# RMS-norm weights applied row-wise with the per-token scale, and the two halves of the normed tokens taken straight from PSUM, in a hybrid decoder layer on eight cores

## The chip, the cores and the metric

One Trainium2 chip, all 8 cores. The time of an execution is device microseconds (us) of the slowest core. TensorE (PE) multiplies, VectorE (DVE), ScalarE (ACT) and GpSimd (POOL) do the elementwise work, and SyncE (SP) issues most transfers (DMAs). Each engine works through its own instructions in the order written; semaphores tie the engines together.

## The reference, cut to what matters

One layer: 16 meta tokens and 1024 tokens of width 1024 are normed, projected by `w_in`, and go through a sparse-attention branch and a gated-delta branch, which are merged and added to the residual. The change touches the first step alone.

```python
def rms_norm(x, w):
    xf = x.astype(jnp.float32)
    y = xf * lax.rsqrt(jnp.mean(xf * xf, axis=-1, keepdims=True) + EPS)
    return (y * w.astype(jnp.float32)).astype(x.dtype)

def hybrid_layer(x, rel_bias, norm_w, w_in, ...):
    h = rms_norm(x, norm_w)          # x: (1, 1040, 1024), norm_w: (1024,)
    p = h @ w_in.astype(x.dtype)     # w_in: (1024, 8792)
    ...
```

## The kernel before, in words

Every core takes 128 query tokens of its own, but norms all 1040 tokens of the history and projects the keys and values of all of them; so the eight programs are alike, and each reads the same weights from HBM.

**The norm stage** (`normed_tokens`) works on nine tiles of tokens in `TILE_ORDER`: the core's own 128 tokens first (position t=0), then the 16 meta tokens (t=1), then seven tiles of 128. For each tile ACT squares and sums the rows (L214), DVE makes the mean (L256), ACT its root (L219), DVE the reciprocal `rstd` (L262) and `xn = xt * rstd` (L272, tokens on partitions). PE transposes `xn` in eight blocks of 128x128 (L314), four to each of two PSUM banks; each such group of four is numbered m=2t and 2t+1 and uses `tr[m % 4]`. After that the feature dimension lies on the partitions, so the norm weights are one number for each partition and block: DVE multiplies the bank by `nwT` into an SBUF ring `h` (L287). ACT copies `h` rounded to fp32r into `h_high` (L242), and for the own tile and the last of the order also exactly into `h_own` (L240, L237). GpSimd subtracts: `h_low = h - h_high` (L206). A product with full accuracy is later made of three fp32r matmuls: high by high, high by low, low by high (`product`, L88, L89, L90).

**The order on each engine is written out by hand.** In loop round t, DVE makes `xn` of tile t, then `h` of tile t-1, then `rstd` of tile t+1 and the mean of tile t+2. ACT in its round t takes the root of tile t+1, squares tile t+2 and makes the high halves of tile t-1. In round 4 ACT also rounds the first feature weights (L246), and in round 5 DVE makes their low half (L298). PE transposes tile t after `xn` of it; after tile t=6 it runs the first projection fill, `("small", 0)` (`early_fills`), which needs the halves of the first five tiles and the weights' low half; then come the transposes of t=7 and t=8 and the fills `("qi", 0)` and `("qi", 1)` on `h_own` (L97). The rest of the program (`projections`, then `branches` and `merge`) follows in each queue. `Plan.fills` lists all projection fills in PE's order; ACT empties most of their banks.

**SP's queue**: tile 0 of x, the identity, tile 1, the 4 KB of norm weights, tiles 2 to 4, the first feature weights, tiles 5 to 8 (`xt` is a ring of `X_RING` = 6 tiles, so tiles 6, 7, 8 wait until `xn` of tiles 0, 1, 2 is made), two blocks of own weights of 1 MB, the other constants, and two more feature weights.

**GpSimd** after its 18 subtractions clears three small regions and then rounds and splits the feature weights one by one (`split`, L602 and L604).

Of the kernel before, what the change touches and what calls it, by code (L numbers as in the profile page):

```python
# [8 lines left out]
P = 128  # L9
D = 1024  # L10
# [5 lines left out]
NT = TP // P  # L16
# [126 lines left out]
class NormSpace:  # L143

    def __init__(self, rows, nc):
        sb = lambda name, shape: rows.enter_context(nc.sbuf_tensor(name, shape, F32))
        self.xt, self.xn, self.junk = sb("xt", [P, X_RING, D]), sb("xn", [P, 2, D]), sb("junk", [P, D])
        self.h, self.nwT, self.nw_rows = sb("h", [P, 4, 4, P]), sb("nwT", [P, KD]), sb("nw_rows", [KD, P])
        self.warm = sb("warm", [P, 1])
# [3 lines left out]
def normed_tokens(nc, keep, space, banks, x_hist, norm_w, const_tab, consts, h_high, h_low, h_own, weights, normed, early_fills):  # L153
# [4 lines left out]
    xt, xn, junk, h, nwT = space.xt, space.xn, space.junk, space.h, space.nwT  # L158
# [6 lines left out]
    nw_loaded, consts_in, warm_ready, nw_turned, nw_ready = (  # L165
        sem(n) for n in ("nw_loaded", "consts_in", "warm_ready", "nw_turned", "norm_w_ready"))
    nw_rows, warm = space.nw_rows, space.warm
    squared, mean_ready, root_ready, rstd_ready = (
        sem(n) for n in ("squared", "mean_ready", "root_ready", "rstd_ready"))
    scaled, turned, weighted = sem("scaled"), sem("turned"), normed.weighted  # L170
    high_ready, low_ready, own_ready = normed.high, normed.low, normed.own

    def place(m):

        t, g = TILE_ORDER[m // 2], m % 2
        c, n = tile_col(t), tile_rows(t)
        return (slice(None), slice(4 * g, 4 * g + 4), slice(c, c + n)), h[:, m % 4, :, 0:n]

    def on_sync(sp):
# [6 lines left out]
        load(0)  # L186
        sp.dma_start(consts[:, 0:P], const_tab[:, 0:P]).then_inc(consts_in, 16)
        load(1)
        sp.dma_start(nw_rows[:], norm_w.rearrange("l (k p) -> (l k) p", p=P)).then_inc(nw_loaded, 16)
# [11 lines left out]
    def on_gpsimd(pool):  # L201
        nc.gpsimd.memset(warm[:], 1.0).then_inc(warm_ready, 1)
        for m in range(2 * NT):
            at, src = place(m)
            pool.wait_ge(high_ready, m + 1)
            nc.gpsimd.tensor_tensor(h_low[at], src, h_high[at], ALU.subtract).then_inc(low_ready, 1)  # L206

    def on_scalar(act):
# [18 lines left out]
        for t in range(NT + 1):  # L227
# [4 lines left out]
            if t >= 1:  # L232
                for m in (2 * t - 2, 2 * t - 1):
                    at, src = place(m)
                    act.wait_ge(weighted, m + 1)
# [16 lines left out]
    def on_vector(dve):  # L252
# [12 lines left out]
        invert(0)  # L265
        for t in range(NT + 1):
            if t < NT:
                n = rows_of(t)
                dve.wait_ge(rstd_ready, t + 1)
                if t >= 2:  # L270
                    dve.wait_ge(turned, 2 * (t - 1))
                nc.vector.tensor_scalar(xn[:n, t % 2], xt[:n, t % X_RING], rstd[:n, t:t + 1], None,  # L272
                                        ALU.mult).then_inc(scaled, 1)
            if t == 0:
                dve.wait_ge(nw_turned, 1)
                nc.vector.tensor_copy(nwT[:], tr[3][:, 0, 0:KD]).then_inc(nw_ready, 1)
                average(1)
            if t == 1:
                dve.wait_ge(nw_ready, 1)
            if t >= 1:  # L280
                n = rows_of(t - 1)
                for g in range(2):
                    m = 2 * (t - 1) + g
                    dve.wait_ge(turned, m + 1)
                    if m >= 4:
                        dve.wait_ge(low_ready, m - 3)
                    nc.vector.tensor_tensor(  # L287
                        h[:, m % 4, :, 0:n], tr[m % 4][:, :, 0:n],
                        nwT[:, 4 * g:4 * g + 4].unsqueeze(2).to_broadcast([P, 4, n]),
                        ALU.mult).then_inc(weighted, 1)  # L290
# [9 lines left out]
    def on_tensor(pe):  # L300
        pe.wait_ge(consts_in, 16)
        pe.wait_ge(nw_loaded, 16)
        nc.tensor.transpose(tr[3][:, 0, 0:KD], nw_rows[:], ident[0:KD, 0:KD]).then_inc(nw_turned, 1)
        for t in range(NT):
            n = rows_of(t)
            pe.wait_ge(scaled, t + 1)
            if t == 1:
                pe.wait_ge(nw_ready, 1)
            for g in range(2):
                if 2 * t + g >= 4:  # L310
                    pe.wait_ge(weighted, 2 * t + g - 3)
# [107 lines left out]
class Normed:  # L419

    def __init__(self, nc, keep):
        sem = lambda n: keep.enter_context(nc.semaphore(n))
        self.weighted, self.high, self.low, self.own = (
            sem(n) for n in ("weighted", "high_ready", "low_ready", "own_ready"))
# [49 lines left out]
def projections(nc, keep, space, free, banks, normed, weights, saves, conv_w, a_log, dt_bias, mask_tab, consts, mask, h_high, h_low, h_own, decay,  # L474
# [59 lines left out]
    def on_sync(sp):  # L534
# [17 lines left out]
        sp.wait_ge(normed.weighted, 2 * NT)  # L552
# [43 lines left out]
    def on_gpsimd(pool):  # L596
# [19 lines left out]
        pool.wait_ge(normed.high, 2 * NT)  # L616
# [4 lines left out]
        split(1)  # L621
# [18 lines left out]
    def fill(pe, n):  # L640
# [9 lines left out]
        if what == "qi":  # L650
            pe.wait_ge(normed.own, 2)
            if n + plan.FIRST_BANK >= plan.BANKS:
                pe.wait_ge(normed.weighted, 2 * NT)
# [1406 lines left out]
```

## Time and profile before

| what | value |
|---|---|
| median of 2 runs | 645.65 us (636.94 and 654.36) |
| the profiled execution, its own time | 635.99 us |
| its span on the slowest core (core 7) | 634.5 us |
| spans of the eight cores | 624.7 to 634.5 us |
| PE, DVE, ACT, POOL busy | 598.6, 444.2, 295.1, 158.0 us |

The span runs from the first to the last instruction of a core; 1.5 us of the profiled time lie around it. The profile cuts the span into 40 slices of 15.9 us and gives the busy share of each engine in tenths. Everything that the change edits lies in the first 40 us.

### The profile page before, as it was taken

How to read it: one execution, taken by the hardware profiler on the slowest of the kernel's cores; microseconds unless marked ns; L12 is line 12 of the kernel's file. 1: busy time of each engine (PE TensorE's matmuls, PEld its weight loads, DVE VectorE, ACT ScalarE, POOL GpSimd, SP SyncE). 2: the span in 40 equal slices, each digit the busy share in tenths (PEclk: the TensorE clock that was granted, in tenths of full speed). 3: DMA queues.
4: the chain of work that ended last, by engine and by line, in shares of the span. 5: the costliest groups of instructions: out<-in, count | busy, mean ns of one | idle time of the engine just before them, and what ended most of it. 6: DMA issues, size and time to landing. Idle time of an engine off the chain costs nothing.

```text
span 634.5 us, 11223 instructions; the slowest of 8 cores (624.7 to 634.5 us)
## 1 busy us (share of the span) xinstructions
PE 598.6 (94%) x4471; PEld 540.1 (85%) x4471; DVE 444.2 (70%) x702; ACT 295.1 (47%) x627; POOL 158.0 (25%) x113
## 2 busy tenths in 40 slices
PE   3799999999999999999999999898889999989997
PEld 2698899999999999999999999787667787988643
DVE  3922569988985999889999999353367757555510
ACT  6636444766866631232223421325464955662500
POOL 2962218444442222323233371000004000000000
PEclk9999999999999999999999999989989989999999
DMA  8945049577487627954644468868841344475910
GB/s 216 289 106 151 1 78 301 153 208 205 156 232 222 182 88 136 240 146 130 157 145 138 144 217 224 243 183 229 182 110 30 85 105 109 109 251 177 339 50 33
DMA packets 125782, 103.03 MB, mean 162 GB/s; under 512 B 25012, under 2 KB 114316, under 8 KB 125660
## 3 DMA queue, kind: packets, MB, share of 16 engines
q1 hardware_dynamic: 108468, 82.04, 48.1%
q10 hardware_dynamic: 17264, 20.29, 9.4%
q8 instruction: 36, 0.59, 0.4%
q14 instruction: 14, 0.11, 0.1%
HBM read 80.04 MB, written 22.00 MB: 161 GB/s over the span
## 4 chain that ended last, share of the span: by engine, by line
PE 85%; ACT 6%; DMA 4%; SPq 2%; issue 1%; POOL 0%; DVE 0%; ACTq 0%; DVEq 0%
PE bank L88 14%; PE bank L90 14%; PE bank L89 14%; PE bank L97 14%; PE bank L1902 4%; PE bank L1353 3%; PE bank L709 3%; PE bank L1395 2%; PE bank L1382 2%; PE bank L1317 2%; PE bank L1402 2%; DMA branch_space<-in_band_tab 2%; PE bank L1481 2%; PE bank L1442 1%; PE bank L695 1%
## 5 line engine op out<-in xcount | busy, mean ns | idle before, releaser
L88 PE MATMUL bank<-h_high,w_high 128*128 128x352 f32 (+3 forms) x600 | 196.6, 328 | 0.0
L90 PE MATMUL bank<-h_high,w_low 128*128 128x352 f32 (+3 forms) x600 | 193.0, 322 | 0.0
L89 PE MATMUL bank<-h_low,w_high 128*128 128x352 f32 (+3 forms) x600 | 192.7, 321 | 0.0
L88 PEld LDWEIGHTS bank<-h_high,w_high 128*128 128x128 f32 (+1 forms) x600 | 112.5, 188 | 1.5 <-ACT early_free L764 1.0
L89 PEld LDWEIGHTS bank<-h_low,w_high 128*128 128x128 f32 (+1 forms) x600 | 112.5, 188 | 0.5
L90 PEld LDWEIGHTS bank<-h_high,w_low 128*128 128x128 f32 (+1 forms) x600 | 112.4, 187 | 0.2
L925 DVE SCALAR_TENSOR_TENSOR early_free<-early_free,cw 128x1040 f32<-128x1040 f32 x48 | 87.4, 1820 | 10.3 <-ACT early_free L802 9.1
L764 ACT ACTIVATE early_free<-bank 128x352 f32<-128x352 f32 (+3 forms) x77 | 32.4, 450 | 112.5 <-PE bank L90 98.2
L602 POOL CAST w_high<-w_raw 128x1024 fp32r<-128x1024 f32 x24 | 27.6, 1151 | 173.2 <-PE bank L90 167.6
L604 POOL TENSOR_TENSOR w_low<-w_raw,w_high 128x1024 fp32r<-128x1024 f32 x24 | 62.2, 2591 | 2.0
L97 PE MATMUL bank<-own_raw,h_own 128*128 128x256 f32 x256 | 60.4, 390 | 0.0
L97 PEld LDWEIGHTS bank<-own_raw,h_own 128*128 128x128 f32 x256 | 49.5, 196 | 8.2 <-issue 1.5
L764 ACT ACTIVATE stage<-bank 128x352 f32<-128x352 f32 (+2 forms) x34 | 14.9, 438 | 58.8 <-PE bank L90 49.7
L903 DVE MAX8 top<-score 128x8 f32<-128x1040 f32 x32 | 39.7, 1240 | 0.7
L905 DVE MATCH_REPLACE8 score<-top,score 128x1040 f32<-128x1040 f32 x32 | 39.2, 1226 | 0.0
L1278 POOL MEMSET branch_space<- 128x1024 f32 x7 | 6.7, 953 | 129.5 <-PE bank L1353 101.6
L971 DVE TENSOR_TENSOR early_free<-early_free 72x124 f32<-72x124 f32 (+15 forms) x31 | 32.6, 1050 | 1.1
L969 DVE TENSOR_TENSOR early_free<-early_free 72x124 f32<-72x124 f32 (+15 forms) x31 | 31.0, 1000 | 0.8
L1902 PE MATMUL bank<-branch_space 128*128 128x512 f32 x64 | 28.0, 593 | 0.5 <-ACT branch_space L1748 0.5
L1714 ACT ACTIVATE branch_space<-bank,out_weight 128x128 f32<-128x128 f32 x72 | 19.6, 390 | 18.8 <-PE bank L1395 18.7
L206 POOL TENSOR_TENSOR h_low<-h,h_high 128x512 fp32r<-128x512 f32 (+1 forms) x18 | 24.0, 1361 | 15.4 <-ACT h_high L242 15.4
L1902 PEld LDWEIGHTS bank<-branch_space 128*128 128x128 f32 x64 | 11.9, 190 | 14.6 <-issue 14.6
(232 smaller groups left out, 949.3 us busy)
## 6 DMA issues: line engine op xcount, KB each, us to landing
own_raw<-in_w_in SPq DMA_DIRECT2D x22, 1024.0 KB, 9.7
w_raw<-in_w_in SPq DMA_DIRECT2D x24, 512.0 KB, 7.5
y_dram<-early_free ACTq DMA_DIRECT2D x16, 576.0 KB, 4.0
branch_space<-y_dram SPq DMA_DIRECT2D x18, 512.0 KB, 5.5
early_free<-grow_dram SPq DMA_DIRECT2D x8, 576.0 KB, 6.1
U_dram<-early_free ACTq DMA_DIRECT2D x8, 576.0 KB, 4.1
xt<-in_x_hist SPq DMA_DIRECT2D x8, 512.0 KB, 7.6
branch_space<-U_dram SPq DMA_DIRECT2D x8, 512.0 KB, 7.5
```

The lines of the kernel that those rows point to most:

```text
L88: nc.tensor.matmul(out, w_high, x_high, start=(k == 0), stop=False)
L89: nc.tensor.matmul(out, w_high, x_low, start=False, stop=False)
L90: last = nc.tensor.matmul(out, w_low, x_high, start=False, stop=(k == len(ws) - 1))
L97: last = nc.tensor.matmul(out, w, x, start=(k == 0), stop=(k == len(ws) - 1))
L604: nc.gpsimd.tensor_tensor(low, raw_w, high, ALU.subtract).then_inc(w_low_ready, 1)
L764: nc.scalar.activation(dst, src, func).then_inc(read_act, 1)
L903: nc.vector.max(top8[:], score[:]).then_inc(step, 1)
L905: nc.vector.match_replace(score[:], top8[:], score[:], PICKED).then_inc(step, 1)
L925: nc.vector.scalar_tensor_tensor(dst, src, w, dst, ALU.mult, ALU.add).then_inc(conved, 1)
L969: nc.vector.tensor_tensor(product_of, factor, final, ALU.mult).then_inc(solved, 1)
L971: nc.vector.tensor_tensor(below, below, product_of, ALU.subtract).then_inc(solved, 1)
L1902: last = nc.tensor.matmul(out[:], ws[:, k], xs[:, k], start=(k == 0), stop=(k == KD - 1))
```

## The change

The norm weights are loaded as a row copied to all 128 partitions (512 KB written from a source of 4 KB), second in SP's queue. DVE multiplies a tile by its `rstd` and by those rows in one `scalar_tensor_tensor`, ahead of the transposes. The bank of the transposes then holds h itself: ACT reads `h_high` and `h_own` from it, and DVE, where it multiplied by `nwT`, now subtracts `h_low = bank - h_high`. That subtraction waits for ACT's high half of the same group. The transpose of the weights, `nwT`, the ring `h`, the semaphore `weighted` and GpSimd's 18 subtractions are gone. A bank is free for new transposes when its low half is made. GpSimd splits feature weight 1 as soon as weight 0 is split and weight 1 has landed, ahead of its three memsets; these still wait for the last low half.

```diff
-        self.h, self.nwT, self.nw_rows = sb("h", [P, 4, 4, P]), sb("nwT", [P, KD]), sb("nw_rows", [KD, P])
-        self.warm = sb("warm", [P, 1])
+        self.norm_w, self.warm = sb("norm_w_rows", [P, D]), sb("warm", [P, 1])
...
-        return (slice(None), slice(4 * g, 4 * g + 4), slice(c, c + n)), h[:, m % 4, :, 0:n]
+        return (slice(None), slice(4 * g, 4 * g + 4), slice(c, c + n)), tr[m % 4][:, :, 0:n]
...
         load(0)
+        sp.dma_start(norm_rows[:], norm_w.to_broadcast([P, D])).then_inc(nw_loaded, 16)
         sp.dma_start(consts[:, 0:P], const_tab[:, 0:P]).then_inc(consts_in, 16)
         load(1)
-        sp.dma_start(nw_rows[:], norm_w.rearrange("l (k p) -> (l k) p", p=P)).then_inc(nw_loaded, 16)
...
         nc.gpsimd.memset(warm[:], 1.0).then_inc(warm_ready, 1)
-        for m in range(2 * NT):
-            at, src = place(m)
-            pool.wait_ge(high_ready, m + 1)
-            nc.gpsimd.tensor_tensor(h_low[at], src, h_high[at], ALU.subtract).then_inc(low_ready, 1)
...
                 for m in (2 * t - 2, 2 * t - 1):
                     at, src = place(m)
-                    act.wait_ge(weighted, m + 1)
+                    act.wait_ge(turned, m + 1)
...
         invert(0)
+        dve.wait_ge(nw_loaded, 16)
         for t in range(NT + 1):
...
-                nc.vector.tensor_scalar(xn[:n, t % 2], xt[:n, t % X_RING], rstd[:n, t:t + 1], None,
-                                        ALU.mult).then_inc(scaled, 1)
+                nc.vector.scalar_tensor_tensor(xn[:n, t % 2], xt[:n, t % X_RING], rstd[:n, t:t + 1], norm_rows[:n],
+                                               ALU.mult, ALU.mult).then_inc(scaled, 1)
             if t == 0:
-                dve.wait_ge(nw_turned, 1)
-                nc.vector.tensor_copy(nwT[:], tr[3][:, 0, 0:KD]).then_inc(nw_ready, 1)
                 average(1)
-            if t == 1:
-                dve.wait_ge(nw_ready, 1)
             if t >= 1:
-                n = rows_of(t - 1)
-                for g in range(2):
-                    m = 2 * (t - 1) + g
-                    dve.wait_ge(turned, m + 1)
-                    if m >= 4:
-                        dve.wait_ge(low_ready, m - 3)
-                    nc.vector.tensor_tensor(
-                        h[:, m % 4, :, 0:n], tr[m % 4][:, :, 0:n],
-                        nwT[:, 4 * g:4 * g + 4].unsqueeze(2).to_broadcast([P, 4, n]),
-                        ALU.mult).then_inc(weighted, 1)
+                for m in (2 * t - 2, 2 * t - 1):
+                    at, src = place(m)
+                    dve.wait_ge(high_ready, m + 1)
+                    nc.vector.tensor_tensor(h_low[at], src, h_high[at], ALU.subtract).then_inc(low_ready, 1)
...
         pe.wait_ge(consts_in, 16)
-        pe.wait_ge(nw_loaded, 16)
-        nc.tensor.transpose(tr[3][:, 0, 0:KD], nw_rows[:], ident[0:KD, 0:KD]).then_inc(nw_turned, 1)
...
-            if t == 1:
-                pe.wait_ge(nw_ready, 1)
             for g in range(2):
                 if 2 * t + g >= 4:
-                    pe.wait_ge(weighted, 2 * t + g - 3)
+                    pe.wait_ge(low_ready, 2 * t + g - 3)
...
-        sp.wait_ge(normed.weighted, 2 * NT)
+        sp.wait_ge(normed.low, 2 * NT)
         sp.dma_start(cw_rows, conv_w[0].rearrange("k (f p) -> (k f) p", p=P)).then_inc(cw_loaded, 16)
...
-        pool.wait_ge(normed.high, 2 * NT)
+        pool.wait_ge(w_low_ready, 1)
+        split(1)
         pool.wait_ge(normed.low, 2 * NT)
         nc.gpsimd.memset(eps[:], EPS).then_inc(zeroed, 1)
         nc.gpsimd.memset(y[:, :, 0:PAD], 0.0).then_inc(zeroed, 1)
         nc.gpsimd.memset(smallT[:, 0:PAD], 0.0).then_inc(zeroed, 1)
-        split(1)
...
             if n + plan.FIRST_BANK >= plan.BANKS:
-                pe.wait_ge(normed.weighted, 2 * NT)
+                pe.wait_ge(normed.low, 2 * NT)
```

## Rows read from the trace of the kernel before

**Rows 1.** The profile's page: span, busy time, PE by 40 slices.

```profile
span 634.5 us, 11223 instructions; the slowest of 8 cores (624.7 to 634.5 us)
...
PE 598.6 (94%) x4471; PEld 540.1 (85%) x4471; DVE 444.2 (70%) x702; ACT 295.1 (47%) x627; POOL 158.0 (25%) x113
...
PE   3799999999999999999999999898889999989997
```

**Rows 2.** Windows: PE, weight load, DVE, ACT, POOL busy; PEclk, DMA share, GB/s.

```profile
10.00:20.00 10.00, 6.14 (x31) 4.83 (x30) 8.11 (x19) 8.56 (x21) 6.12 (x6) 1.00 0.96 267
...
60.00:100.00 40.00, 40.00 (x243) 36.62 (x242) 24.83 (x24) 17.17 (x35) 10.09 (x6) 1.00 0.31 77
...
300.00:400.00 100.00, 100.00 (x605) 97.93 (x604) 97.79 (x111) 28.30 (x41) 32.72 (x19) 1.00 0.58 168
```

**Rows 3.** Whom PE waited for, whole span: us in total, times, longest.

```profile
PE bank L314 <- DVE xn L272: 8.2, 6, 2.8
...
PE bank L1422 <- DMA branch_space<-in_band_tab: 2.8, 1, 2.8
```

**Rows 4.** Timeline of PE: start, duration, line, operation, count.

```profile
26.12 1.97 PE L314 MATMUL bank<-consts,xn 128*128 128x128 f32 x8 [2.83 <-DVE xn L272]
27.73 0.64 PE L88 MATMUL bank<-h_high,w_high 128*88 128x352 f32 x1
...
33.27 1.91 PE L314 MATMUL bank<-consts,xn 128*128 128x128 f32 x16
```

**Rows 5.** Timeline of DVE, rounds 4 to 6.

```profile
17.35 1.86 DVE L272 TENSOR_SCALAR xn<-xt,rstd 128x1024 f32<-128x1024 f32 x1
19.13 1.27 DVE L287 TENSOR_TENSOR h<-bank,nwT 128x512 f32<-128x512 f32 x2
20.33 0.15 DVE L262 RECIPROCAL rstd<-root 128x1 f32<-128x1 f32 x1
20.40 0.13 DVE L256 TENSOR_SCALAR mean<-ssq 128x1 f32<-128x1 f32 x1
20.51 0.75 DVE L272 TENSOR_SCALAR xn<-xt,rstd 128x1024 f32<-128x1024 f32 x1
...
22.99 1.40 DVE L298 TENSOR_TENSOR w_low<-w_raw,w_high 128x704 fp32r<-128x704 f32 x1
24.31 1.75 DVE L272 TENSOR_SCALAR xn<-xt,rstd 128x1024 f32<-128x1024 f32 x1
```

**Rows 6.** Timeline of ACT, rounds 1 to 3.

```profile
10.72 1.06 ACT L214 ACTIVATE junk<-xt 128x1024 f32<-128x1024 f32 x1 [0.39 <-DMA xt<-in_x_hist]
...
11.78 0.61 ACT L240 ACTIVATE h_own<-h 128x512 f32<-128x512 f32 x1
12.30 0.61 ACT L242 ACTIVATE h_high<-h 128x512 fp32r<-128x512 f32 x1
...
14.99 0.38 ACT L242 ACTIVATE h_high<-h 128x64 fp32r<-128x64 f32 x2
15.30 0.20 ACT L219 ACTIVATE root<-mean 128x1 f32<-128x1 f32 x1
15.48 1.06 ACT L214 ACTIVATE junk<-xt 128x1024 f32<-128x1024 f32 x1
...
16.68 1.23 ACT L242 ACTIVATE h_high<-h 128x512 fp32r<-128x512 f32 x2
```

**Rows 7.** Timeline of POOL: one pair of subtractions.

```profile
17.39 2.96 POOL L206 TENSOR_TENSOR h_low<-h,h_high 128x512 fp32r<-128x512 f32 x2 [0.89 <-ACT h_high L242]
```

**Rows 8.** Two later DVE lines: duration ns min/median/max, first and last start.

```profile
L925 DVE SCALAR_TENSOR_TENSOR early_free<-early_free,cw x48: 1291/1302/3375, 87.6 to 365.4; 128x1040 f32<-128x1040 f32 x48
L946 DVE TENSOR_TENSOR early_free<-bank,consts x24: 541/547/558, 110.6 to 224.7; 128x384 f32<-128x384 f32 x24
```

**Rows 9.** DMA issues: KB each, median us from issue to landing.

```profile
early_free<-grow_dram SPq DMA_DIRECT2D x8, 576.0 KB, 6.1
xt<-in_x_hist SPq DMA_DIRECT2D x8, 512.0 KB, 7.6
```

More of the change, by code:

```diff
@@ L157, in normed_tokens @@
     ident = consts[:, 0:P]
-    xt, xn, junk, h, nwT = space.xt, space.xn, space.junk, space.h, space.nwT
+    xt, xn, junk, norm_rows = space.xt, space.xn, space.junk, space.norm_w
     ssq, mean, root, rstd = space.ssq, space.mean, space.root, space.rstd
@@ L164, in normed_tokens @@
     rows_of = lambda j: tile_rows(TILE_ORDER[j])
-    nw_loaded, consts_in, warm_ready, nw_turned, nw_ready = (
-        sem(n) for n in ("nw_loaded", "consts_in", "warm_ready", "nw_turned", "norm_w_ready"))
-    nw_rows, warm = space.nw_rows, space.warm
+    nw_loaded, consts_in, warm_ready, warm = sem("nw_loaded"), sem("consts_in"), sem("warm_ready"), space.warm
     squared, mean_ready, root_ready, rstd_ready = (
         sem(n) for n in ("squared", "mean_ready", "root_ready", "rstd_ready"))
-    scaled, turned, weighted = sem("scaled"), sem("turned"), normed.weighted
+    scaled, turned = sem("scaled"), sem("turned")
     high_ready, low_ready, own_ready = normed.high, normed.low, normed.own
@@ L422, in __init__ @@
         sem = lambda n: keep.enter_context(nc.semaphore(n))
-        self.weighted, self.high, self.low, self.own = (
-            sem(n) for n in ("weighted", "high_ready", "low_ready", "own_ready"))
+        self.high, self.low, self.own = (sem(n) for n in ("high_ready", "low_ready", "own_ready"))
         self.consts = sem("other_consts_in")
```

## The prediction

> **What bounds the kernel now.** I read the page first. Its busy row and its row of 40 slices show PE at 94% of the span, and slices 0 and 1 are the only long stretch in which it is not full [rows 1]. The windows say the same in numbers: PE is busy 6.14 of the 10 us from 10 to 20, and 40.00 of 40 from 60 to 100; the four windows from 60 to 400 us all read 100%, the first and the last of them are shown [rows 2]. In the table of PE's waits the greatest single source is `xn` made by DVE, 8.2 us, and the longest DMA wait, 2.8 us, comes far behind the norm and hangs on transfers that wait for PE's own progress [rows 3]. So nothing behind 60 us can take up a shift of the start: whatever moves the first projection fill moves the end by as much. DVE is 97.79% busy from 300 to 400 us [rows 2], but its work there hangs on PE's fills too and moves with them.
>
> The point to follow is therefore PE's timeline. The transposes of tile t=6 begin at 26.12 us, having waited for `xn`, and the first fill begins at 27.73, 1.61 us after them [rows 4]. GpSimd's low halves of the five tiles it needs are ready by then. The fill ends where the transposes of t=7 and t=8 begin, at 33.27 [rows 4]. From there PE is fed. So I ask at which time `xn` of t=6 is ready after the change.
>
> **What the change removes.** The trace of DVE shows how a round goes: `xn`, a pair of `h`, then reciprocal and mean, and the next `xn`. From 17.35 to 20.51 a round lasts 3.16 us [rows 5]. `xn` takes 0.75 us alone but 1.86 at 17.35, while GpSimd runs its pair of subtractions from 17.39 [rows 5, 7]; the pair of `h` at 19.13, which reads a bank, is not stretched (0.60 us from start to start) beside that same pair [rows 5, 7]. All 18 subtractions go from GpSimd, and the stretching with them. In return the tile is now multiplied by rows: a `scalar_tensor_tensor` with two SBUF inputs, for which the trace has 48 cases of 1040 columns with a median of 1302 ns and a lowest of 1291 [rows 8]. For 1024 columns that is 1.28 us. So `xn` goes from 0.75 or 1.86 us to 1.28: on DVE alone that is a wash to a small gain.
>
> The Trainium skill ("VectorE: DVE Perf Modes", The perf-mode tier table) says that an fp32 operation on one tensor in SBUF makes two results a cycle and one on two tensors only one. The trace agrees, 0.75 us for the one against 1.30 for the other [rows 5, 8]; with that page's formula for two tensors the estimate would be 1.22 us, which would move the sum by 0.1 us.
>
> **The low halves on DVE.** They cost what `h` cost, an operation on a bank and an SBUF operand of 512 columns: 0.60 us from start to start [rows 5]. The nearest rows on both sides: 384 columns of bank and SBUF take 0.547 us, hardly varying (0.541 to 0.558) [rows 8], and 704 columns of two SBUF operands beside GpSimd take 1.40 [rows 5], which is 1.02 for 512. I take 0.60, because it is the same shape and source; 1.02 is the upper end.
>
> **The wait that is added, and the loop that it closes.** This is the main term. Before, DVE's `h` of tile t-1 waited only for the transposes. Now the low half waits for ACT's high half. Queued behind it on DVE are the reciprocal of t+1, the mean of t+2 and the next `xn`. ACT's next round begins with a root that needs just that mean, and ACT's high halves come after that root and after the next square. So each round of ACT waits for the end of DVE's round, and each round of DVE ends only after ACT's high halves. Take E as the end of a mean on DVE. Then, from the rows:
> - root starts 0.04 later, and the square 0.18 after it (15.30 to 15.48); the high halves start 1.20 after the square (15.48 to 16.68) [rows 6];
> - the pair of high halves takes 1.23 us [rows 6]. From the bank instead of SBUF I take the same; a saving of 0.1 us would be 0.4 in the sum. The low half of the first group runs beside the second;
> - low half of the second group 0.04 + 0.60, 0.07 to the mean, 0.13 the mean itself [rows 5].
>
> Together 0.04 + 0.18 + 1.20 + 1.23 + 0.04 + 0.60 + 0.07 + 0.13 = 3.49 us a round, against 3.16 before. The next `xn` (1.28) lies in the shadow of ACT's 2.65 and costs nothing there, which is also why the relief from GpSimd buys nothing.
>
> **The start.** Tile 3 of x is what ACT waits for in its round 1: its square begins at 10.72, released by the DMA [rows 6]. The broadcast of 512 KB stands ahead of it in SP's queue. From 10 to 20 us the DMA engines are 0.96 busy at 267 GB/s [rows 2], so 524,288 bytes push all that follows by 1.96 us: the square begins at 12.68. (A broadcast of 576 KB in this kernel lands in 6.1 us, a tile of x in 7.6 [rows 9]; it is no slower than an ordinary load. The bounds: 0, if the engines had room, and 3.9, twice the price, if eight cores that read one row get in each other's way.) The first `xn` may wait a few tenths for it, which this square hides. After the square 1.20, then four copies of the own tile, three at 0.52 from start to start (11.78 to 12.30) and one of 0.61 [rows 6]: the high half ends at 16.05, the low half and the mean at 16.05 + 0.04 + 0.60 + 0.07 + 0.13 = 16.9 = E2.
>
> The round of the 16 meta tokens: 0.04 + 0.18 + 1.20 + 0.38 for its two copies [rows 6] + about 0.4 on DVE = 2.2, so E3 = 19.1. Three rounds of 3.49 give E6 = 29.6. ACT's rounding of the first weights in round 4 fits into the time in which DVE makes the low half. In round 5 DVE splits weight 0: 1.32 us from start to start (22.99 to 24.31) [rows 5], before `xn` of t=6. So `xn` of t=6 runs from 30.9 to 32.2 and its transposes start at 32.25 instead of 26.12: **+6.1 us**.
>
> **What is late next, and what stays hidden.** The first fill starts at 32.25 + 1.61 = 33.9 and lasts its 5.5 us (27.73 to 33.27) [rows 4], to 39.4. `xn` of t=7 (about 33.4 to 34.7) and t=8 (about 36.7 to 38.0) are made under it. If the fill were not there they would cost another 3 us. SP's load of tile 8 waits for `xn` of t=2, now about 18.2 us, and the own weights and feature weights 1 and 2 stand behind it. These are some 3.7 MB, at 267 GB/s 14 us, so all have landed by 33 us; the own weights are wanted at about 41. No cost; it would take more than 8 us further delay. The convolution rows wait in SP's queue for the last low half, wanted only after the third `small` fill. The removed transpose of the weights and its copy were off the path: nothing. GpSimd's three memsets still wait for the last low half; the split of weight 1, which comes earlier, was not waited for before.
>
> That split now falls at about 31 to 35 us. Beside GpSimd the two-input operation has a worst case of 3375 ns against 1302 [rows 8]; if it hits `xn` of t=6 it costs up to 2.1 us, if it hits t=7 or t=8 the fill covers it. I take 0, as its weights land only at about 31 us.
>
> **The sum**: 635.99 + 6.1 = 642.1 us for an execution like the profiled one, 0.95% slower. The bounds of the unknown costs: broadcast -2.0 to +1.9, copies from the bank -0.4, low half up to +2.8 (four rounds of 0.7), split 0 to +2.1, which gives 639.7 to 649. The median shown, 645.65, is of two runs 17.4 us apart, and the profiled one lies at the lower of them. I forecast 642; the range reaches higher for a median that falls between such runs.
>
> **Rivals.**
>
> 1. *The relief counts and the loop does not close.* If DVE's own work set the pace, a round would be 1.28 + 1.20 + 0.07 + 0.13 = 2.7 us against 3.16: over five rounds 2.4 us sooner, less 2.0 for the broadcast, so 635.6. For it: DVE is 8.11 of 10 us busy [rows 2] and its `xn` is what PE waits for [rows 3]. Against it: the mean stands behind the low halves in DVE's order, so ACT cannot run ahead. Chance 0.13, the bounds of a small gain with it.
>
> 2. *The broadcast lands late (the other side: slower by over 2%).* DVE's first `xn`, and with it every later step, waits for `norm_rows`. I have it landing at about 7.8 us, where the first `xn` can start. Eight cores each read the same 4 KB 128 times. From there each microsecond is one of the end. The result passes 2% (12.9 us, 7 more than my sum) if it lands after about 16 us, some 15 us after its issue; the 6.1 us of the nearest broadcast speaks against it [rows 9]. At 20 us it would give 653. Chance 0.06.
>
> 3. *The split of weight 1 collides.* Worked out above, alone 642 + 2 = 644; with the slower low half as well 647 to 649. The Trainium skill ("GPSIMD Engine Reference", Key points) says that GpSimd shares its SBUF interfaces with VectorE and that operations with two SBUF inputs contend with it. The trace agrees in the worst case of 3375 ns [rows 8]. Chance 0.11.
>
> **Chances.** The forecast (640 to 646) 0.70, the rivals 0.13, 0.06 and 0.11. A measurement of this kernel can tell about 2% from no change. Slower by over 2%: rival 2 and the tail of rival 3, 0.09. Faster by over 2% would need 12.9 us out of a stage in which PE idles some 16 us in all (the digits 3 and 7 of the first two slices of 15.9 us): 0.02. Within 2%: 0.89. The range is 635 to 655: it takes in rival 1, the bounds, and a median half way between runs as far apart as the two shown.
>
> **What would show it.** In the profile after: `xn` at about 1.28 us everywhere but beside the split; DVE idle before the low halves, released by ACT's `h_high`; ACT idle before a root or before high halves; a distance of about 3.5 us between `xn` of neighbouring tiles; transposes of t=6 at about 32 us and the first fill at about 34; behind 60 us the same picture, shifted. The loop is refuted if the distance is 3.0 us or less, the broadcast's price if ACT's fourth square starts at 10.7. I would be wrong altogether if PE found idle time behind the norm in which the shift is lost.

## The result and the profile after

Over 20 executions of the changed kernel and 19 of the one before, the ratio of the times is **1.0074, with a 95% interval from 1.0052 to 1.0096**: the change makes the kernel 0.74% slower, some 4.7 us, and all of the interval lies on that side. The median after is 641.41 us, the profiled execution took 637.15. (In some executions of any kernel the cores of a die ran at a lower granted clock, among them 13 of these 19, at 651.77 us and more, and 8 of these 20; the ratio, and the medians of 635.2 us before and 639.9 after that go with it, are of the others, and of two profiled ones below, the second of "before with the wait" and that of "rows alone", only the start is read.) The range of 635 to 655 holds the result. That the forecast of 642.0 us lies so close to 641.41 is in part luck: it was made as 635.99 + 6.1, and the measured step is 4.7. And set beside the 645.65 us that was shown for the kernel before, 642.0 reads as 0.6% faster, while what was measured is slower. That is the first thing to explain below.

The page of the profile after, core 6 now being the slowest; the rows answer to [rows 1]:

```profile
span 635.6 us, 11187 instructions; the slowest of 8 cores (627.9 to 635.6 us)
...
PE 595.2 (94%) x4470; PEld 539.1 (85%) x4470; DVE 444.9 (70%) x701; ACT 294.1 (46%) x627; POOL 133.9 (21%) x95
...
PE   1598999999999999999999999998879999989997
```

The digits of the first two slices have gone from 3 and 7 to 1 and 5. Of these two profiled executions the slowest cores differ by only 1.1 us, but the mean over the eight cores went from 629.8 to 633.3. GpSimd lost 24 us of work, and DVE hardly gained: 444.2 to 444.9.

Whom PE waited for, in the profile after; this row was 8.2 us in [rows 3]:

```profile
PE bank L294 <- DVE xn L266: 19.4, 6, 8.8
```

The two rows do not count the same: the 8.8 us are PE's wait from the start of the program, of which before 6.7 stood in another row, ahead of the transpose of the weights:

```profile
6.71 0.24 PE L303 MATMUL bank<-consts,nw_rows 8*128 8x8 f32 x1 [6.71 <-DMA nw_rows<-in_norm_w]
```

So it is 14.9 us before against 19.4 after, 4.5 us more on these two cores.

PE's timeline, beside [rows 4]. The transposes of t=6 and the first fill come about 4 us later than in the core shown before:

```profile
30.22 1.97 PE L294 MATMUL bank<-consts,xn 128*128 128x128 f32 x8 [1.95 <-DVE xn L266]
31.84 0.64 PE L88 MATMUL bank<-h_high,w_high 128*88 128x352 f32 x1
...
37.43 1.91 PE L294 MATMUL bank<-consts,xn 128*128 128x128 f32 x16
```

DVE's timeline, rounds 4 to 6, beside [rows 5]:

```profile
21.76 1.28 DVE L266 SCALAR_TENSOR_TENSOR xn<-xt,rstd,norm_w_rows 128x1024 f32<-128x1024 f32 x1
23.56 1.29 DVE L274 TENSOR_TENSOR h_low<-bank,h_high 128x512 fp32r<-128x512 f32 x2 [0.52 <-ACT h_high L235]
24.77 0.15 DVE L255 RECIPROCAL rstd<-root 128x1 f32<-128x1 f32 x1
24.84 0.14 DVE L249 TENSOR_SCALAR mean<-ssq 128x1 f32<-128x1 f32 x1
24.96 1.28 DVE L266 SCALAR_TENSOR_TENSOR xn<-xt,rstd,norm_w_rows 128x1024 f32<-128x1024 f32 x1
26.76 1.29 DVE L274 TENSOR_TENSOR h_low<-bank,h_high 128x512 fp32r<-128x512 f32 x2 [0.52 <-ACT h_high L235]
...
28.09 0.88 DVE L282 TENSOR_TENSOR w_low<-w_raw,w_high 128x704 fp32r<-128x704 f32 x1
28.89 1.28 DVE L266 SCALAR_TENSOR_TENSOR xn<-xt,rstd,norm_w_rows 128x1024 f32<-128x1024 f32 x1
```

A round is 24.96 - 21.76 = 3.20 us. In it DVE stands idle for 0.52 us, released by ACT's high half: the new wait. ACT in the same rounds, beside [rows 6]:

```profile
21.81 0.20 ACT L212 ACTIVATE root<-mean 128x1 f32<-128x1 f32 x1 [0.99 <-DVE mean L249]
21.92 1.04 ACT L207 ACTIVATE junk<-xt 128x1024 f32<-128x1024 f32 x1
22.86 0.19 ACT L207 ACTIVATION_READ_ACCUMULATOR junk<-xt 128x1 f32 x1
22.95 1.06 ACT L235 ACTIVATE h_high<-bank 128x512 fp32r<-128x512 f32 x2
```

ACT stands idle for 0.99 us ahead of the root, released by DVE's mean. Each waits for the other once in a round; that is the loop, closed. The chain can be read off: the mean ends at 21.78, root 21.81, square 21.92, first high half 22.95 to 23.53, low halves 23.56 to 24.8, mean 24.84, and on.

These later rounds are not where the delay arises, though. It is whole at the third tile, t=2. Its `xn` stands behind the low halves of the core's own tile, and these behind the four copies that ACT makes of that tile. DVE before (core 7), where the pair of `h` waited for nothing of ACT:

```profile
10.67 1.27 DVE L287 TENSOR_TENSOR h<-bank,nwT 128x512 f32<-128x512 f32 x2
...
12.04 0.75 DVE L272 TENSOR_SCALAR xn<-xt,rstd 128x1024 f32<-128x1024 f32 x1
```

and after (core 6):

```profile
14.29 0.69 DVE L274 TENSOR_TENSOR h_low<-bank,h_high 128x512 fp32r<-128x512 f32 x1 [1.09 <-ACT h_high L235]
15.26 0.69 DVE L274 TENSOR_TENSOR h_low<-bank,h_high 128x512 fp32r<-128x512 f32 x1 [0.28 <-ACT h_high L235]
...
16.06 1.28 DVE L266 SCALAR_TENSOR_TENSOR xn<-xt,rstd,norm_w_rows 128x1024 f32<-128x1024 f32 x1
```

On the mean of the eight cores `xn` of t=2 starts at 12.3 us before and at 16.0 after, and `xn` of t=6 at 24.5 and 28.4: 3.7 us late at t=2, 3.9 at t=6. (1.5 of the 3.7 are there at t=1 already, 11.7 against 10.2, from the broadcast below.) From t=2 to t=6 it takes 12.3 us before and 12.4 after, so in the later rounds the waits of the loop and the relief from GpSimd about cancel. (The round of 3.16 us in [rows 5] is one of the long ones; on the mean of the cores the two rounds from t=3 to t=5 last 2.6 us each before and 3.3 after, and the ones on both sides of them are shorter after: 1.9 against 2.8, and 3.9 against 4.3 with the split of weight 0.)

The start, ACT again. Before, on core 7, the fourth square began at 10.72 [rows 6] and the second, of the 16 meta tokens, at 7.33, without a wait:

```profile
7.33 1.04 ACT L214 ACTIVATE junk<-xt 16x1024 f32<-16x1024 f32 x1
```

After, on core 6:

```profile
5.29 1.06 ACT L207 ACTIVATE junk<-xt 128x1024 f32<-128x1024 f32 x1 [2.99 <-DMA xt<-in_x_hist]
...
8.86 1.06 ACT L207 ACTIVATE junk<-xt 16x1024 f32<-16x1024 f32 x1 [2.00 <-DMA xt<-in_x_hist]
...
12.16 1.04 ACT L207 ACTIVATE junk<-xt 128x1024 f32<-128x1024 f32 x1
```

Tile 1 of x, 64 KB, now stands behind the 512 KB of the broadcast, and ACT waits 2.00 us for it. DVE's first `xn` waits only 0.34 for the rows themselves.

### The profile page after: what moved, and what is told of

Read it like the earlier page. It is cut to its first block, busy times and chain, and to the rows that moved or that the text cites. A ratio compares the mean times of both kernels' runs of the same rounds, so it can differ in the third digit from the quotient of the medians.

```text
span 635.6 us, 11187 instructions; the slowest of 8 cores (627.9 to 635.6 us)
## 1 busy us (share of the span) xinstructions
PE 595.2 (94%) x4470; PEld 539.1 (85%) x4470; DVE 444.9 (70%) x701; ACT 294.1 (46%) x627; POOL 133.9 (21%) x95
## 4 chain that ended last, share of the span: by engine, by line
PE 86%; ACT 6%; DVE 3%; DMA 2%; SPq 1%; issue 1%; ACTq 0%; DVEq 0%
PE bank L88 15%; PE bank L90 15%; PE bank L89 15%; PE bank L97 13%; PE bank L1881 4%; PE bank L1332 3%; PE bank L688 3%; PE bank L1374 2%; PE bank L1361 2%; PE bank L1296 2%; PE bank L1381 2%; PE bank L1460 2%; DMA xt<-in_x_hist 1%; PE bank L1421 1%; PE bank L674 1%; PE bank L1445 1%
## 5 line engine op out<-in xcount | busy, mean ns | idle before, releaser
L904 DVE SCALAR_TENSOR_TENSOR early_free<-early_free,cw 128x1040 f32<-128x1040 f32 x48 | 88.5, 1844 | 10.8 <-ACT early_free L781 9.6
L97 PE MATMUL bank<-own_raw,h_own 128*128 128x256 f32 x256 | 58.0, 380 | 1.1 <-DVE branch_space L1589 1.1
L97 PEld LDWEIGHTS bank<-own_raw,h_own 128*128 128x128 f32 x256 | 47.8, 190 | 7.9 <-issue 1.3
L743 ACT ACTIVATE stage<-bank 128x352 f32<-128x352 f32 (+2 forms) x34 | 14.8, 436 | 58.8 <-PE bank L90 49.8
L884 DVE MATCH_REPLACE8 score<-top,score 128x1040 f32<-128x1040 f32 x32 | 39.2, 1225 | 0.0
L294 PE MATMUL bank<-consts,xn 128*128 128x128 f32 (+1 forms) x72 | 14.7, 375 | 19.4 <-DVE xn L266 19.4
L294 PEld LDWEIGHTS bank<-consts,xn 128*128 128x128 f32 (+1 forms) x72 | 12.2, 205 | 21.5 <-DVE xn L266 12.6
L1693 ACT ACTIVATE branch_space<-bank,out_weight 128x128 f32<-128x128 f32 x72 | 19.6, 388 | 19.4 <-PE bank L1374 19.3
```

The costliest lines, as they stand in the source:

```text
L97: last = nc.tensor.matmul(out, w, x, start=(k == 0), stop=(k == len(ws) - 1))
L743: nc.scalar.activation(dst, src, func).then_inc(read_act, 1)
L884: nc.vector.match_replace(score[:], top8[:], score[:], PICKED).then_inc(step, 1)
L904: nc.vector.scalar_tensor_tensor(dst, src, w, dst, ALU.mult, ALU.add).then_inc(conved, 1)
```

## The experiments

Each runs on all eight cores. A time in the table is a mean over the eight cores of one profiled execution, read from the timeline of each core: the start of ACT's fourth square (tile 3), of PE's first fill, and of the second small fill, `("small", 1)`, and the time from there to the end of the span. The ratio is to the kernel before, of times, with its interval.

| kernel | 4th square | first fill | second small fill | to the end | ratio |
|---|---|---|---|---|---|
| before | 10.5 | 28.0 | 38.5 | 591.3 | 1 |
| before, second trace | 10.8 | 28.1 | 38.5 | 592.5 | |
| changed | 12.1 | 31.4 | 41.9 | 591.4 | 1.0074 (1.0052 to 1.0096) |
| changed, second trace | 13.1 | 32.4 | 42.8 | 592.4 | |
| mean first | 12.4 | 30.8 | 40.9 | 592.1 | 1.0017 (0.9994 to 1.0040) |
| before with the wait | 11.1 | 31.2 | 41.5 | 591.3 | 1.0042 (0.9997 to 1.0087) |
| before with the broadcast | 12.4 | 30.2 | 41.0 | 589.2 | 1.0035 (1.0004 to 1.0067) |
| changed, no broadcast | 11.0 | 30.8 | 41.1 | 591.1 | 1.0038 (1.0008 to 1.0069) |
| before with rows | 12.5 | 32.8 | 43.5 | | 1.0085 (1.0048 to 1.0123) |
| mean first, rows by PE | 11.1 | 28.7 | 39.2 | 590.4 | 1.0008 (0.9982 to 1.0033) |
| changed, fill early | 12.8 | 29.8 | 42.1 | 590.7 | 1.0081 (1.0054 to 1.0109) |
| low halves later | 11.1 | 28.9 | 39.2 | 591.6 | 1.0020 (0.9987 to 1.0054) |
| mean first, tile 1 first | 12.7 | 30.2 | 40.2 | 592.4 | 1.0021 (1.0000 to 1.0042) |

**Mean first.** The loop is opened in the changed kernel.

```diff
             if t == 0:
                 average(1)
+            if t + 1 < NT:
+                invert(t + 1)
+            if t + 2 < NT:
+                average(t + 2)
             if t >= 1:
                 for m in (2 * t - 2, 2 * t - 1):
...
-            if t + 1 < NT:
-                invert(t + 1)
-            if t + 2 < NT:
-                average(t + 2)
```

> The changed kernel with one edit: in each DVE round the reciprocal of tile t+1 and the mean of tile t+2 stand ahead of the two low halves of tile t-1 and no longer behind them. Theory loop (ACT's round waits for the mean, the mean for the low halves, these for ACT's high halves): the distance of neighbouring xn falls from 3.2 us to 2.7 or 2.8, what DVE's own work takes, and the first fill starts on the mean of the cores at about 28.5 instead of 31.4 us; ratio to the kernel before 1.001 to 1.003. Rival broadcast (the 512 KB ahead of x are the price): tiles of x then set the pace, the fill still starts at 30.5 or later, ratio 1.006. Rival two-input xn (1.28 us is the price): no change, fill at 31.4.

Measured: 1.0017, as the loop theory had it, and the interval excludes the ratio of the changed kernel. In the trace the gain is smaller than expected: fill at 30.8, where the rival "broadcast" had put it, against 31.4 and 32.4 in the two traces of the changed kernel. Core 4, DVE:

```profile
18.75 0.15 DVE L255 RECIPROCAL rstd<-root 128x1 f32<-128x1 f32 x1
20.66 0.15 DVE L249 TENSOR_SCALAR mean<-ssq 128x1 f32<-128x1 f32 x1 [1.76 <-ACT junk L207]
...
25.42 1.27 DVE L266 SCALAR_TENSOR_TENSOR xn<-xt,rstd,norm_w_rows 128x1024 f32<-128x1024 f32 x1
...
29.00 1.28 DVE L266 SCALAR_TENSOR_TENSOR xn<-xt,rstd,norm_w_rows 128x1024 f32<-128x1024 f32 x1
...
31.51 1.27 DVE L266 SCALAR_TENSOR_TENSOR xn<-xt,rstd,norm_w_rows 128x1024 f32<-128x1024 f32 x1
```

Late rounds do fall to 2.51 us (29.00 to 31.51), what DVE's own work takes. But earlier the mean waits 1.76 us for a square, which itself waited for its tile of x (ACT, same core):

```profile
19.48 1.06 ACT L207 ACTIVATE junk<-xt 128x1024 f32<-128x1024 f32 x1 [1.86 <-DMA xt<-in_x_hist]
```

With the loop open, the tiles of x, late behind the broadcast, are next in line. Neither theory alone is enough. And the edit opens only a part of the loop: `xn` of t=2 still stands behind the low halves of the own tile, and starts at 16.1 on the mean, no sooner than in the changed kernel (16.0).

**The wait alone, in the kernel before** (timed twice, the second time with more rounds).

```diff
+            if t >= 1:
+                dve.wait_ge(high_ready, 2 * t)
             if t + 1 < NT:
                 invert(t + 1)
```

> The kernel before with one wait added: DVE waits for ACT's two high halves of tile t-1 before the reciprocal and the mean of its round. That closes the loop in the old kernel, without the rows, the broadcast or any move of work. Theory loop: a round grows to root, square, high halves and a mean, about 3.2 us and more, as the h pair must come first and GpSimd still stretches xn; the first fill starts 1.5 to 3 us later than 28.0 (29.5 to 31). Rivals broadcast and two-input xn: no change, 28.0 to 28.3.

> The kernel before with the one added wait that closes the loop, timed in more rounds than the first time. Theory loop: the fill starts at about 31.2 again and the ratio is 1.004 to 1.006. Rival: the 3 us of its start are given back later, ratio 1.000 to 1.002.

Measured: the first fill at 31.2 in the traces of both timings, against 28.0 and 28.1. One wait, with nothing moved, brings most of the delay, and 2.3 us of it by `xn` of t=2 (14.6 against 12.3). DVE of the first trace, core 3:

```profile
23.43 0.16 DVE L262 RECIPROCAL rstd<-root 128x1 f32<-128x1 f32 x1 [0.70 <-ACT h_high L242]
...
26.60 0.16 DVE L262 RECIPROCAL rstd<-root 128x1 f32<-128x1 f32 x1 [0.70 <-ACT h_high L242]
```

The round is 3.17 us and 0.70 of it is the wait. The ratio of 1.0042, from the second timing, fits, but its interval just reaches 1; the first gave none. The trace agrees that the delay is not given back: 591.3 us from the second small fill to the end, as before.

**The broadcast alone, in the kernel before.**

```diff
         load(0)
+        sp.dma_start(space.spare[:], norm_w.to_broadcast([P, D])).then_inc(spare_in, 16)
         sp.dma_start(consts[:, 0:P], const_tab[:, 0:P]).then_inc(consts_in, 16)
```

> The kernel before with a second load of the norm weights added, the broadcast of 512 KB at the place it has in the changed kernel; nobody reads it but the first weights' low half waits for it. Theory loop with my price of the broadcast: tiles of x come 2 us later, ACT's first squares with them, and the first fill starts 0.5 to 2.0 us later (28.5 to 30.0). Rival broadcast as the main price: 3.4 us later, as late as the changed kernel, 31.4.

Measured: the fourth square starts at 12.4 on the mean against 10.5 and 10.8, so the price of the bytes was 1.6 to 1.9 us, near my 1.96. The fill comes 2.2 us later, a little more than the upper end of what I expected, and well under the changed kernel's. Core 4, ACT; the gap is ahead of the small tile, as in the changed kernel:

```profile
5.13 1.06 ACT L215 ACTIVATE junk<-xt 128x1024 f32<-128x1024 f32 x1 [2.82 <-DMA xt<-in_x_hist]
...
9.06 1.06 ACT L215 ACTIVATE junk<-xt 16x1024 f32<-16x1024 f32 x1 [2.36 <-DMA xt<-in_x_hist]
...
12.40 1.04 ACT L215 ACTIVATE junk<-xt 128x1024 f32<-128x1024 f32 x1
```

**The changed kernel without the broadcast.**

```diff
-        sp.dma_start(norm_rows[:], norm_w.to_broadcast([P, D])).then_inc(nw_loaded, 16)
...
+        nc.gpsimd.memset(norm_rows[:], 1.0).then_inc(nw_loaded, 1)
```

> The changed kernel with the broadcast taken away: GpSimd fills the rows with ones, so the norm weights are left out of the computation. Theory loop: the rounds keep 3.2 us; only the start is sooner, by 1 to 2 us, so the first fill starts at 29.4 to 30.4 instead of 31.4. Rival broadcast as the main price: it starts at about 28.0, as in the kernel before.

This kernel leaves the norm weights out of its result. Measured: fill at 30.8, 0.6 and 1.6 us before the two traces of the changed kernel, and 2.7 after the kernel before. The fourth square is back at 11.0. The rounds still last 3.20 us (21.54 to 24.74 on core 7). So all of the change but the broadcast costs 2.7 us here.

**Rows alone, in the kernel before.** `xn` is made with two inputs; the bank is copied to `h`; GpSimd keeps the low halves.

```diff
-                nc.vector.tensor_scalar(xn[:n, t % 2], xt[:n, t % X_RING], rstd[:n, t:t + 1], None,
-                                        ALU.mult).then_inc(scaled, 1)
+                nc.vector.scalar_tensor_tensor(xn[:n, t % 2], xt[:n, t % X_RING], rstd[:n, t:t + 1], norm_rows[:n],
+                                               ALU.mult, ALU.mult).then_inc(scaled, 1)
...
+                    nc.vector.tensor_copy(h[:, m % 4, :, 0:n], tr[m % 4][:, :, 0:n]).then_inc(weighted, 1)
```

> The kernel before with the rows alone: broadcast as in the changed kernel, xn made with two inputs, and DVE copies the bank to the ring h where it multiplied; GpSimd keeps the low halves and no wait closes the loop. Theory loop plus broadcast (each about half of the price): ratio 1.003 to 1.005, the same as the broadcast alone (1.0035), first fill at about 30.2. Rival two-input xn: beside GpSimd it costs as much as the loop, ratio 1.007 or more and the fill at 31.4 or later.

Here the rival won: 1.0085, and the latest fill of all, 32.8. Of this kernel, first the line of `xn` on core 1, with duration ns min/median/max:

```profile
L274 DVE SCALAR_TENSOR_TENSOR xn<-xt,rstd,norm_w_rows x9: 1261/2287/2409, 7.7 to 35.6; 128x1024 f32<-128x1024 f32 x8, 16x1024 f32<-16x1024 f32 x1
```

DVE's timeline on core 3, round 6:

```profile
30.28 2.28 DVE L274 SCALAR_TENSOR_TENSOR xn<-xt,rstd,norm_w_rows 128x1024 f32<-128x1024 f32 x1
32.48 1.27 DVE L289 COPY h<-bank 128x512 f32<-128x512 f32 x2
```

and GpSimd's on the same core:

```profile
22.98 10.71 POOL L207 TENSOR_TENSOR h_low<-h,h_high 128x512 fp32r<-128x512 f32 x6 [1.75 <-ACT h_high L243]
```

Beside GpSimd's two-input subtractions the two-input `xn` takes 2.28 us in place of 1.28, while the copies from the bank keep their pace. GpSimd too is slower: six in 10.71 us are 1.79 each, against 1.48 in [rows 7] beside the one-input `xn`. So the rows could only be afforded because GpSimd was emptied; in the changed kernel the same line of `xn` reads, on core 6:

```profile
L266 DVE SCALAR_TENSOR_TENSOR xn<-xt,rstd,norm_w_rows x9: 1264/1285/1647, 7.4 to 34.1; 128x1024 f32<-128x1024 f32 x8, 16x1024 f32<-16x1024 f32 x1
```

**Both prices taken away.** Mean first, and the rows made on the chip: 4 KB are loaded ahead of tile 0, PE multiplies a row of ones by them, DVE copies two banks.

```diff
-        sp.dma_start(norm_rows[:], norm_w.to_broadcast([P, D])).then_inc(nw_loaded, 16)
+        sp.dma_start(space.nw_row[:], norm_w).then_inc(nw_loaded, 16)
...
+            nc.tensor.matmul(banks[6 + g][:], space.one_row[:], space.nw_row[:, 512 * g:512 * g + 512],
+                             start=True, stop=True).then_inc(nw_spread, 1)
...
+            nc.vector.tensor_copy(norm_rows[:, 512 * g:512 * g + 512], banks[6 + g][:]).then_inc(nw_ready, 1)
```

> The changed kernel with both prices taken away: the mean and the reciprocal ahead of the low halves, and the rows made on the chip (a load of 4 KB ahead of tile 0, a row of ones times the weights on PE into two banks, two copies by DVE) in place of the broadcast of 512 KB. Theory loop plus broadcast: what is left is DVE's shorter round without GpSimd in its way; first fill at 27.0 to 28.5 and ratio 0.996 to 1.000. Rival: a third cost sits in the change (two-input xn, GpSimd's split of weight 1), ratio 1.002 or more.

Measured: 1.0008, fill at 28.7. Both a little above what I gave, and no different from the kernel before in time. With the two edits together 2.7 of the 3.4 us (3.7 of 4.4 by the second trace) are gone; what is left is 0.6 or 0.7 us. Against the changed kernel without the broadcast (30.8) the order of the mean is worth 2.1 us. The price of the wait is not gone whole: `xn` of t=2 starts at 14.8 on the mean, 2.5 us later than before, since it still stands behind the low halves of the own tile, and the shorter rounds behind it win most of that back (`xn` of t=6 at 25.8 against 24.5 and 24.7). On core 3 the copies of the rows end just as the first mean is wanted (ACT's sum of squares is out at 6.91), and the last rounds take 2.5 us:

```profile
6.25 0.69 DVE L262 COPY norm_w_rows<-bank 128x512 f32<-128x512 f32 x1 [1.02 <-PE bank L294]
6.94 0.15 DVE L252 TENSOR_SCALAR mean<-ssq 128x1 f32<-128x1 f32 x1
...
26.12 1.27 DVE L272 SCALAR_TENSOR_TENSOR xn<-xt,rstd,norm_w_rows 128x1024 f32<-128x1024 f32 x1
...
28.64 1.27 DVE L272 SCALAR_TENSOR_TENSOR xn<-xt,rstd,norm_w_rows 128x1024 f32<-128x1024 f32 x1
```

**Is it the first fill that counts?** In the changed kernel, PE's order alone:

```diff
-            if t == 6:
+            if t == 5:
                 early_fills.tensor(pe, 0)
-        early_fills.tensor(pe, 1)
+            if t == 7:
+                early_fills.tensor(pe, 1)
```

> The changed kernel with PE's order changed alone: the first fill after the transposes of t=5 instead of t=6, since it needs only the first five tiles, and the second fill between the transposes of t=7 and t=8. In the profile after, the low halves of the fifth tile are ready at 28.0 and the weights' low half at 28.9, the fill starts at 31.8. Theory (the start of the first fill is what moves the end): fill at about 29.2 on the mean of the cores, ratio 1.003 to 1.005 if the transposes behind it cost nothing. Rival: the later tiles are wanted just as much, PE stalls by 2 us or more ahead of the second small fill, ratio 1.007 as in the changed kernel.

The rival won, though not by the stall of 2 us that it named. The first fill starts at 29.8, but the second small fill at 42.1, where it was 41.9 and 42.8, and the ratio is 1.0081. PE on core 7:

```profile
31.74 0.56 PE L88 MATMUL bank<-h_high,w_high 128*88 128x352 f32 x1 [0.85 <-DVE w_low L282]
...
37.33 1.91 PE L294 MATMUL bank<-consts,xn 128*128 128x128 f32 x16
39.08 1.95 PE L97 MATMUL bank<-h_own,own_raw 128*128 128x128 f32 x16
41.33 1.09 PE L294 MATMUL bank<-consts,xn 128*128 128x128 f32 x8 [0.31 <-DVE xn L266]
```

The transposes of t=6 had been made in time in which PE waited anyway; now they stand behind the fill together with t=7, and t=8 follows with a wait of 0.31 us. What fixes the end is the start of the second small fill, behind which nothing is idle for long.

**Low halves one round later**, on top of the version without either price: `h_low` of tile t-2 in round t, so that no `xn` stands behind a wait for ACT.

```diff
-            if t >= 1:
-                for m in (2 * t - 2, 2 * t - 1):
+            if t >= 2:
+                for m in (2 * t - 4, 2 * t - 3):
```

> The version without broadcast and with the mean ahead of the low halves, and in addition the low halves one round later (tile t-2 in round t), so that no xn stands behind a wait for ACT's high halves. Theory (what sets the pace is which operation of DVE waits for ACT): xn of t=2 starts at about 12.5 instead of 14.8, that of t=6 at about 24.5 instead of 25.8; the transposes of t=6 now wait for the low halves of t=4 of the same round, 1.4 us; so the first fill starts at 27.5 to 28.7 and the second small fill at 38.0 to 39.2; ratio 0.998 to 1.001. Rival: x tiles arrive too late for it, no change from 28.7 and 39.2.

The mean start of `xn` of t=2 did come to 12.4, of t=6 to 25.1 instead of 25.8, but the fill starts at 28.9 and the second small fill at 39.2 as without it. The next `xn`, of t=3, comes no sooner (16.6 against 16.4): ahead of it DVE waits for ACT's root and square (0.67 and 0.87 us on core 3), which stand behind the copies of the own tile in ACT's order. And on core 5 a wait has moved to PE, whose transposes now wait for a bank:

```profile
PE bank L305 <- DVE h_low L284: 6.4, 5, 3.1
```

**Tile 1 ahead of the broadcast**, with the mean first: `load(1)` moved up one place in SP's queue.

> The changed kernel with the mean and reciprocal ahead of the low halves, and tile 1 of x (64 KB) ahead of the broadcast in SP's queue. Theory: part of the broadcast's price is that the small tile 1 waits behind it, while all later tiles still come 2 us late; the first fill 0 to 1 us sooner than 30.8 without that move, ratio 1.000 to 1.002. Rival: the order of the first loads decides all of it, fill at 28.7 as without the broadcast, ratio 0.999.

Measured: 1.0021 and fill at 30.2, as the theory had it. The second square starts early again (6.4 to 7.5 us), but the fourth at 12.7: the bytes are in front of tiles 2 and 3 in any case.

**The second traces.**

> The kernel before once more, for a second trace: the first fill at 28.0 and the second small fill at 38.5 within 0.7 us.

> The changed kernel once more, for a second trace: how far the means over the cores vary from one execution to the next. The first fill at 31.4 and the second small fill at 41.9 within 0.7 us.

The kernel before repeats within 0.2 us at both fills (0.3 at the fourth square). The changed one came 1.0 us later, more than I had allowed, and the difference is there at the fourth square already (13.1 against 12.1). So the means of kernels with the broadcast are good to about 1 us, and the order of mean first, tile 1 first and the changed kernel among each other rests on the ratios.

## Why the prediction was right and where it was wrong

**The sum against the profiled execution was right in sign and cause, somewhat large in size.** It said +6.1 us or 0.95%; measured are 0.74% (0.52 to 0.96%), and in the traces 3.4 to 4.4 us at the first fill.

**The step that failed is the last of the sum: how 635.99 us stands to the median of the runs shown.** The prediction says the profiled execution lies at the lower of the two runs, and then gives 642 as *the* time. A change of +0.95% belongs on the base with which it is compared. Against 645.65 it would have been 651.8; against runs like the profiled one, 642. By giving 642 beside a base of 645.65 it named a slowdown with a number that is a speed-up. The working and the number did not say the same thing. What the runs showed in its place: a base of 635.2 us and a result of 639.9, near the profiled 635.99 and 637.15. Of the 19 executions of the kernel before none lay near 645.65; the nearest took 636.94 and 651.77.

**Where the 6.1 us were too much.** `xn` of t=6 was to start at 30.9 and started at 28.9 on core 6. Term by term: the mean E2 ended at 16.1, not 16.9; the round of the meta tokens took 1.9, not 2.2; the three rounds together 10.2, not 10.5; the split of weight 0 took 0.80, not 1.32. The greatest part of the delay, as in the sum, lies in the start: E2 is 4.0 us behind the same mean before (12.06 on core 7), where the sum had 4.8.

**Mis-sized term: the round.** I had 3.49 us, it is 3.20. The chain goes through the *first* high half and both low halves, not through both high halves and one low half, which costs about the same (1.82 us to the start of the reciprocal, against 1.87). The difference lies elsewhere: 1.20 us from the square to the high halves came from a row in which ACT's copies start just as DVE's `h` ends [rows 6]; without that it is 1.03 (21.92 to 22.95). From root to square it is 0.11, not 0.18. The copies from a bank take 0.48 from start to start against 0.52, but only the first of a pair is on this chain. Three such rounds would be 0.9 us of the sum; only 0.3 came of it on core 6, as the first of the three lasted 3.8 us (mean to mean, 17.84 to 21.64), with ACT waiting for a tile of x. I set the 3.49 beside 3.16 "before", but 3.16 is one long round, not what a round took (2.6 on the mean from t=3 to t=5).

**Mis-sized term: the split of weight 0.** I took 1.32 us from a row beside GpSimd's subtractions. GpSimd is silent now, and it takes 0.80 from start to start. The relief from GpSimd, which I called worth nothing, is worth 0.5 us here.

**The low halves** took the 0.60 us that I gave them (two in 23.56 to 24.77). The bound of four rounds of 0.7 does not follow from its row: 1.02 against 0.60 is 0.42 for the one low half in my chain.

**The broadcast.** Price 1.96 us; with it alone the fourth square came 1.6 to 1.9 us later. I had it enter at tile 3; it enters at tile 1, which stands right behind it. It does not add up with the loop as in my sum. Fill delays over the kernel before are 2.2 us for the broadcast alone, 3.2 for the wait alone, 2.7 for all of the change but the broadcast, and 3.4 to 4.4 for both.

**`xn` at 1.28 us** was right, 1.285 in the middle, and hidden under ACT's part of the round as said. That it is so only while GpSimd is silent, "rows alone" showed. The Trainium skill ("GPSIMD Engine Reference", Key points) has the rule that I cited for the split, that operations with two SBUF inputs contend with GpSimd; the trace agrees, 2.28 against 1.28 us.

**The split of weight 1** started at 33.6 on core 6 and stretched `xn` of t=8 to 1.65 us, under the fill, as said: no cost.

**That a shift of the start moves the end by as much** held for the second small fill, not for the first fill, which I had named. From the second small fill to the end it is 589 to 592.5 us in every trace of the table that has it; as that spread is nearly as large as the delays, the ratios bear more of the weight. Times 636 us they agree with the delay of the second small fill within 1.6 us in each of the ten kernels that have one (4.7 against 3.4 and 4.3 for the changed kernel, 5.4 against 5.0 for the rows alone, 0.5 against 0.7 for rows by PE).

**Rivals.** The relief without the loop (635.6) did not come. With the mean ahead of the low halves, and the broadcast still there as in this rival, late rounds did last 2.5 us, yet the ratio was 1.0017; with the broadcast gone as well it was 1.0008. The late broadcast did not come: the rows were there 6.1 us after their issue on core 6.

**What stays open**: whether the 0.6 or 0.7 us that "mean first, rows by PE" still loses at the first fill are the wait for ACT's copies of the own tile. It is in the trace at `xn` of t=2, but the one edit that freed this `xn` (low halves later) did not bring the next one sooner, and no kernel made the copies in another order. Open too is the difference between 3.4 to 4.4 us of start and the 4.7 us of the ratio, which its interval (3.3 to 6.1) does not resolve. No version tried beats the kernel before.

## What to carry to other kernels

When an operation moves to another engine, write down what stands behind it in that engine's order: here the low halves, standing ahead of a mean of 0.14 us, made two engines wait for each other, most of all in the first round, where ACT had four copies to make; and 512 KB queued ahead of a small tile did the rest. A repeated round is easy to read, but the delay need not arise there: compare the start of each tile, before and after, and see at which one the distance opens. Durations taken from rows beside a busy GpSimd are not the durations after GpSimd is emptied, and a distance between two starts can hide a wait that ends in the same instant. Put a forecast change on the same base as the number it will be read against.

## What the runs showed of the hardware that I had not expected

- Two-input operations on DVE and on GpSimd stretch each other: 128x1024 takes 1.28 us alone and 2.28 beside GpSimd, 128x704 takes 0.88 against 1.40, and GpSimd's 128x512 goes from 1.48 us, beside a one-input `xn`, to 1.79; operations that read a bank keep 0.60 from start to start.
- The broadcast of 4 KB to 512 KB behaved as a load of 512 KB: it pushed the fourth square by 1.6 to 1.9 us. That square starts, on the mean of the cores, at 12.1 to 13.1 us in the seven traces with the broadcast and at 10.5 to 11.1 in the seven without.
